# A decoder step's compressed keys and values for the prompt, by pairs of taps and between the token tiles of the last K/V projection

## The diff under test

The compression moves into unit 5, in four steps behind the products of token tiles 1, 2, 4 and 7. Unit 3's transposes become matmuls against every second column of the identity, so that the even and the odd tokens of a tile come to the two halves of the partitions, and ScalarE stores them by tap. One stationary block then holds a pair of taps (contracted over 128 partitions) for both halves of a compressed row, the first 16 tokens and the last 16; 8 such matmuls make the keys' sums and 8 the values'. One matmul against two identities beside each other adds the halves, the second shifted by one row. VectorE makes the position sum by products and reductions of the whole weights of keys or values, and the rotary embedding of the sample rows moves into units 4 and 5. The weights are loaded once unit 5's weights are split; GpSimd's clearing of the diagonal blocks is gone. The first score of attention stands before the last transpose of unit 5.

```diff
+    W1P = sb("w1p", O_RAW, [2, 8, 2, HD])
+    PSM = sb("pos_w1", O_RAW + 2048, [16 * HD])
+    KCB = sb("kcb", O_RAW + 2048, [P])
+    VCB = sb("vcb", O_RAW + 2176, [P])
+    CMB = sb("cmp_mask_bf", O_RAW + 2304, [NT, 64], BF16)
+    PPS = sb("pos_pairs", o_ + 704, [2, 8, 2])
+    PSS = sb("pos_sum", o_ + 128, [2, HD])
+    CMP = sb("cmp_taps", O_F + 6144, [2, 2, 8, 64])
...
+        sp.wait_ge(half_split, halves_plain)
+        for c in range(2):
+            for x in range(2):
+                sp.dma_start(W1P[:, c, :, x, :], a["c_cmp_w1"][0, c, 1024 * x:1024 * x + 1024].rearrange("(j p) o -> p j o", p=P)).then_inc(ld["w1"], 16)
+            sp.dma_start(W2S[:, c], a["c_cmp_w2"][0, c]).then_inc(ld["w1"], 16)
...
-        sp.wait_ge(e("w1_zero"), 2)
-        load_w1(1, ld["w1"])
-        sp.wait_ge(e("w1_zero"), 3)
-        for h in range(2):
-            hp = slice(64 * h, 64 * h + 64)
-            for c in range(2):
-                sp.dma_start(W2B[hp, c, hp], a["c_cmp_w2"][0, c]).then_inc(ld["w1"], 16)
...
-        sp.wait_ge(half_split, halves_plain)
+        sp.wait_ge(e("hid"), 2)
...
-        for c in range(2):
-            pool.wait_ge(w_used, 5 + c)
-            st(nc.gpsimd.memset(W1B[0:64, c, :, 64:128], 0.0))
-            st(nc.gpsimd.memset(W1B[64:128, c, :, 0:64], 0.0), e("w1_zero"))
-        pool.wait_ge(e("kv_done"), 1)
-        st(nc.gpsimd.memset(HKV, 0.0))
-        st(nc.gpsimd.memset(W2B[0:64, :, 64:128], 0.0))
-        st.fire(nc.gpsimd.memset(W2B[64:128, :, 0:64], 0.0), e("w1_zero"))
...
@@ -1117,8 +1098,10 @@
             if u == 3:
                 pe.wait_ge(e("kv_tok"), t)
                 b = tq.acquire(pe)
-                for i in range(2):
-                    last = nc.tensor.transpose(ps[:, 4 + b, P * i:P * i + P], KV[:, t - 1, P * i:P * i + P], ID)
+                for i in range(4):
+                    for par in range(2):
+                        last = mm(ps[64 * par:64 * par + 64, 4 + b, 64 * i:64 * i + 64], lhsT=KV[:, t - 1, 64 * i:64 * i + 64],
+                                  rhs=ID[:, par:P:2], start=True, stop=True)
                 last.then_inc(tq.full, 1)
...
+        def compress(step):
+
+            if step == 0:
+                pe.wait_ge(ld["w1"], 6 * 16)
+                pe.wait_ge(tq.free, tq.p)
+            if step < 2:
+                for j in range(8):
+                    last = mm(ps[:, 4, P * step:P * step + P], lhsT=W1P[:, step, j].rearrange("p x o -> p (x o)"),
+                              rhs=CMP[:, step, :, j, :], start=(j == 0), stop=(j == 7))
+                if step:
+                    last.then_inc(e("hid"), 1)
+            elif step == 2:
+                pe.wait_ge(e("hid_gelu"), 1)
+                pe.wait_ge(e("cmp_sbuf"), 1)
+                mm(ps[0:64, 5, 0:256], lhsT=SH, rhs=HB.rearrange("p a m -> p (a m)"), start=True, stop=True)
+                for c in range(2):
+                    last = mm(ps[0:64, 5, 256 + c:257 + c], lhsT=PSS[:, c], rhs=G[:, GIO + 1:GIO + 2], start=True, stop=True)
+                last.then_inc(e("hid"), 1)
+            else:
+                pe.wait_ge(e("hid_gelu"), 2)
+                for g in range(2):
+                    gc = slice(64 * g, 64 * g + 64)
+                    mm(ps[gc, 4, 256:320], lhsT=W2S[:, 0, :], rhs=HKS[:, 0, gc], start=True, stop=True)
+                    last = mm(ps[gc, 4, 320:384], lhsT=HKS[:, 1, gc], rhs=W2S[:, 1, :], start=True, stop=True)
+                last.then_inc(e("cmp_psum"), 1)
+
         for u in range(3, 6):
             weights(u)
             for t in range(9):
@@ -1157,30 +1166,14 @@
                 last.then_inc(p1.full, 1)
                 if t >= 2:
                     transpose_k(u, t - 1)
+                if u == 5 and t in (1, 2, 4, 7):
+                    compress((1, 2, 4, 7).index(t))
             pe.wait_ge(p1.full, p1.p)
             pe.sem_inc(w_used, 1)
-            transpose_k(u, 8)
-
-        drain(p1, tq, tr)
-        for c in range(2):
-            if c:
-                pe.wait_ge(ld["w1"], (2 + 4) * 16)
-            else:
-                pe.wait_ge(w1_first, w1_before + 32)
...
-            last.then_inc(e("hid"), 1)
-        pe.wait_ge(e("cmp_sbuf"), 1)
-        for c in range(2):
-            last = mm(ps[:, 0, 64 + c:65 + c], lhsT=PBA[:, c, :], rhs=G[:, GIO + 1:GIO + 2], start=True, stop=True)
-        last.then_inc(e("cmp_psum"), 1)
-        pe.wait_ge(e("hid_gelu"), 2)
-        mm(ps[:, 3, 0:P], lhsT=W2B[:, 0, :], rhs=HKV[:, 0, :], start=True, stop=True)
-        mm(ps[:, 3, P:2 * P], lhsT=HKV[:, 1, :], rhs=W2B[:, 1, :], start=True, stop=True).then_inc(e("cmp_psum"), 1)
-        pe.wait_ge(e("cmp_sbuf"), 3)
-
-
+            if u < 5:
+                transpose_k(u, 8)
+
+        drain(p1, tq)
...
         ot_before.append(p1.p)
+        pe.wait_ge(e("cmp_sbuf"), 3)
         scores(0)
+        transpose_k(5, 8)
+        drain(tr)
...
         def k_out(t):
             q = tq.take(act)
-            st(A(KTT[:, 0:2, P * (t - 1):P * t], ps[:, 4 + q, 0:256].rearrange("p (h c) -> p h c", h=2), CP), tq.free)
+            dst = CMP[:, :, :, :, 8 * (t - 1):8 * t].rearrange("p c g j m -> p (c g) m j")
+            st(A(dst, ps[:, 4 + q, 0:256].rearrange("p (x m j) -> p x m j", x=4, m=8), CP), tq.free)
...
                     st.mark(p1.free)
                 if u == 3 and t >= 2:
                     k_out(t - 1)
+                if u == 5 and t == 3:
+                    act.wait_ge(e("hid"), 1)
+                    act.wait_ge(e("cmp_sbuf"), 1)
+                    for x in range(2):
+                        hp = slice(64 * x, 64 * x + 64)
+                        src = ps[hp, 4, 0:256].rearrange("p (a m) -> p a m", m=64)[:, :, x:x + 63]
+                        st(A(HB[hp, :, 0:63], src, CP), e("hid_gelu") if x else None)
+                if u == 5 and t == 6:
+                    act.wait_ge(e("cmp_sbuf"), 2)
+                    for i in range(2):
+                        st(A(HKS[:, i, :], ps[0:64, 5, P * i:P * i + P], ACT.Gelu_apprx_tanh, bias=PB[0:64, i:i + 1]), e("hid_gelu") if i else None)
+                    st(A(CMB, CC[:, 1024:1536].rearrange("p (t c) -> p t c", t=NT), CP))
             if u == 3:
                 k_out(8)
-
-        act.wait_ge(e("kv_done"), 1)
-        st(A(IDB, ID, CP))
-        st(A(CAUS, CC[:, 1536:1664], CP))
-        st(A(EDGE, CC[:, 1664:1792], CP))
-        st(A(CMB, CC[:, 1024:1536].rearrange("p (t c) -> p t c", t=NT), CP))
-        act.wait_ge(e("cmp_sbuf"), 2)
-        for c in range(2):
-            act.wait_ge(e("hid"), c + 1)
-            for h in range(2):
-                hp = slice(64 * h, 64 * h + 64)
-                ins = A(HKV[hp, c, 64 * h:64 * h + NCMP], ps[hp, 1 + c, 0:NCMP], ACT.Gelu_apprx_tanh, bias=PB[hp, c:c + 1])
-                st(ins, e("hid_gelu") if h else None)
+                st(A(IDB, ID, CP))
+                st(A(CAUS, CC[:, 1536:1664], CP))
+                st(A(EDGE, CC[:, 1664:1792], CP))
...
+        tab = G[0:8, GRP:GRP + 128]
+
+        def sample_queries():
+
+            for c in (0, 256):
+                rope(CSR[:, c:c + 256], CS[:, c:c + 256], tab, 4, None, 8)
+
+        def sample_keys():
+
+            rope(CS[:, 768:896], CS[:, 768:896], tab, 2, None, 8)
+            rope(CS[:, 1024:1152], CS[:, 1024:1152], tab, 2, e("cs_roped"), 8)
+
+        def position_sum():
+
+            for par in range(2):
+                hp = slice(64 * par, 64 * par + 64)
+                st(cp(PPS[hp], POST[hp].rearrange("p (c x j t) -> p c j x t", c=2, x=2, j=8)[:, :, :, :, par]))
+            st(V.memset(HB[:, :, 63:64], 0.0))
+            st(tt(SH, ID[:, 0:64], ID[:, 64:128], ADD))
+            v.wait_ge(ld["w1"], 6 * 16)
+            for c in range(2):
+                w3 = PSM.rearrange("p (a o) -> p a o", o=HD)
+                st(tt(w3, W1P[:, c].rearrange("p j x o -> p (j x) o"), bc(PPS[:, c].rearrange("p j x -> p (j x)").unsqueeze(2), [P, 16, HD]), MUL))
+                st(V.reduce_sum(PSS[:, c], PSM.rearrange("p (a o) -> p o a", o=HD), AX))
+            st(V.memset(KCB, 0.0))
+            st(V.memset(VCB, 0.0), e("cmp_sbuf"))
+
+        def position_bias():
+
+            v.wait_ge(e("hid"), 2)
+            st(cp(PB[0:64, :], ps[0:64, 5, 256:258]), e("cmp_sbuf"))
+
+        def compressed():
+
+            v.wait_ge(e("cmp_psum"), 1)
+            for g in range(2):
+                gc = slice(64 * g, 64 * g + 64)
+                st(cp(KCB[gc, gc], ps[gc, 4, 256:320]))
+                st(cp(VCB[gc, gc], ps[gc, 4, 320:384]), e("cmp_sbuf") if g else None)
+
+        compress_steps = {(4, 3): sample_queries, (5, 1): position_sum, (5, 4): sample_keys, (5, 5): position_bias, (5, 8): compressed}
         for u in (4, 5):
             c = 256 * (u - 3)
 
@@ -2083,32 +2123,12 @@
                 rope(KV[:, t - 1, c:c + P], KV[:, t - 1, c:c + P], CC[:, P * (t - 1):P * t], 2, e("k_roped"))
                 if t >= 2:
                     kr_out(t - 1)
```

(83 more changed lines are left out.)

## What the kernel has to compute

```python
CMP_LEN, CMP_STRIDE, C_KV_HEADS, C_DH = 32, 16, 2, 64
def compress(kv_raw, pos_emb, w1, w2):
    B, L = kv_raw.shape[:2]
    n_cmp = (L - CMP_LEN) // CMP_STRIDE + 1
    idx = jnp.arange(n_cmp)[:, None] * CMP_STRIDE + jnp.arange(CMP_LEN)[None, :]
    blk = kv_raw[:, idx] + pos_emb.transpose(1, 0, 2)[None, None, :, :, None, :]
    blk = blk.transpose(0, 1, 3, 4, 2, 5).reshape(B, n_cmp, 2, C_KV_HEADS, CMP_LEN * C_DH)
    hid = jax.nn.gelu(jnp.einsum('bnchi,cio->bncho', blk, w1))
    out = jnp.einsum('bncho,cop->bnchp', hid, w2)
    return out[:, :, 0], out[:, :, 1]
...
h = x * (1.0 + scale[:, None]) + shift[:, None]
aq, af, ai, az, bx, bz, cq, ckv, cg, cz, mg = jnp.split(h @ w_in, splits, axis=-1)
...
kv = ckv.reshape(B, T, 6, C_KV_HEADS, C_DH)   # cmp k, cmp v, slc k, slc v, win k, win v
kc, vc = compress(full[:, :, 0:2], cmp_pos, cmp_w1, cmp_w2)
o_cmp, p_cmp = cmp_attention(q, pos, kc, vc)
```

## Baseline

| what | value |
|---|---|
| time, median of 3 runs | 1936.98 us (1932.56 to 1937.11) |
| the profiled execution: its time, its span | 1933.48 us, 1931.7 us |
| TensorE matmul busy (PE) | 1674.0 us, 87% |
| VectorE busy (DVE) | 956.4 us, 50% |
| ScalarE busy (ACT) | 560.4 us, 29% |
| GpSimd busy (POOL) | 482.3 us, 25% |
| chain that ended last: TensorE, VectorE | 12%, 3% of the span |

### One profiled run, no edit

How to read it: one execution, slowest core, us unless ns; L and a number is a source line. 1 busy time by engine, 2 the same in 40 slices (tenths; PEclk the granted TensorE clock), 3 DMA queues, 4 the chain that set the end, 5 groups by cost and what they waited for, 6 DMA issues and landing times. The chain is left out here.

```text
span 1931.7 us, 30119 instructions
## 1 busy us (share of the span) xinstructions
PE 1674.0 (87%) x11718; PEld 1480.8 (77%) x11718; DVE 956.4 (50%) x1621; ACT 560.4 (29%) x1111; POOL 482.3 (25%) x468
## 2 busy tenths in 40 slices
PE   7899978988886999999898977979778986999797
PEld 3789965666665788888797976969677975899697
DVE  0650466666550222332221594849453365568576
ACT  0312125544431222323111442425231356100000
POOL 2022101000010221211202672737263212124400
PEclk9999959999988999999998987979888997999899
DMA  8401140000005444433233101111021101444322
GB/s 301 140 12 45 23 101 1 1 2 1 2 10 125 124 122 118 112 110 92 70 110 122 41 26 42 48 36 42 24 77 56 48 24 45 155 152 145 133 78 77
DMA packets 166848, 144.57 MB, mean 75 GB/s; under 512 B 55318, under 2 KB 156722, under 8 KB 165810
## 3 DMA queue, kind: packets, MB, share of 16 engines
q1 hardware_dynamic: 157714, 128.90, 22.3%
q10 hardware_dynamic: 8992, 13.74, 2.0%
HBM read 117.32 MB, written 29.40 MB: 76 GB/s over the span
## 5 line engine op out<-in xcount | busy, mean ns | idle before, releaser
L1019 PE MATMUL ps<-w_hi,h_hi 128*128 128x256 f32 x792 | 228.8, 289 | 19.1 <-DVE h_lo L2482 13.7
L1019 PE MATMUL ps<-h_hi,w_hi 128*128 128x344 f32 x648 | 221.9, 342 | 9.7 <-issue 3.0
L1019 PE MATMUL ps<-w_lo,h_hi 128*128 128x256 f32 x792 | 224.5, 283 | 0.0
L1019 PE MATMUL ps<-w_hi,h_lo 128*128 128x256 f32 x792 | 224.2, 283 | 0.0
L1019 PE MATMUL ps<-h_lo,w_hi 128*128 128x344 f32 x648 | 215.3, 332 | 0.0
L1019 PE MATMUL ps<-h_hi,w_lo 128*128 128x344 f32 x648 | 214.7, 331 | 0.0
L1019 PEld LDWEIGHTS ps<-w_hi,h_hi 128*128 128x128 f32 x792 | 151.5, 191 | 20.6 <-issue 14.5
L1019 PE MATMUL ps<-h_hi,wg_hi 128*128 128x344 f32 x432 | 146.7, 340 | 14.9 <-ACT gate_stage L1762 13.6
L901 POOL CAST w_hi<-w_raw 128x1024 fp32r<-128x1024 f32 (+1 forms) x50 | 53.9, 1078 | 405.3 <-DMA w_raw<-in_w_in 176.0
L1019 PEld LDWEIGHTS ps<-w_lo,h_hi 128*128 128x128 f32 x792 | 151.5, 191 | 0.0
L1019 PEld LDWEIGHTS ps<-w_hi,h_lo 128*128 128x128 f32 x792 | 151.5, 191 | 0.0
(11 more groups left out here) (433 smaller groups left out, 3588.2 us busy)
## 6 DMA issues: line engine op xcount, KB each, us to landing
w_raw<-in_w_in SPq DMA_DIRECT2D x46, 512.0 KB, 5.1
sgm<-gate_spill SPq DMA_DIRECT2D x22, 516.0 KB, 6.1
gate_spill<-gate_stage ACTq DMA_DIRECT2D x54, 172.0 KB, 2.5
w_raw<-in_w_in SPq DMA_DIRECT2D x34, 256.0 KB, 3.6
adw<-in_ada_w SPq DMA_DIRECT2D x8, 1024.0 KB, 11.2
pgc<-in_cache_nsa_kv SPq DMA_DIRECT2D x128, 64.0 KB, 2.4
pg<-in_cache_nsa_kv SPq DMA_DIRECT2D x64, 128.0 KB
w_raw<-in_w_branch SPq DMA_DIRECT2D x12, 512.0 KB, 5.0
```

What stands on the lines that cost most here:

```text
L1019: last = mm(out, lhsT=l, rhs=r, start=(i == 0 and j == 0), stop=(i == n - 1 and j == 2))
```

## A guess before measuring

TensorE's order of work was taken as the bound; 35.6 us gained between the stages, less 3.5, 1.3, 4.8 and 1.0 us added in the projection, makes 25 us: 1912 us, range 1904 to 1921.

## Timing with the edit

Change in run time: -1.4%.

The changed kernel took 1908.16 us (median of 4 runs, 1905.87 to 1910.31) beside 1937.05 us for the kernel before (4 runs, 1932.56 to 1942.01): a ratio of 0.9856, interval 0.9831 to 0.988, or 28.9 us less by the medians. In a second batch of runs it took 1911.55 us beside 1935.03 us: 0.9874, interval 0.9842 to 0.9905.

A forecast was written before the change was run, and what follows sets the result against it.

The forecast's parts named there:

- What held the stretch before: Between projection and attention, 38.9 us: 128 tap matmuls, position sums, bias, Gelu and second layer, one waiting for the other.
- The stretch left over: Between the stages after the change: last tile's copy and rope, then four copies of about 0.25 us; gap 3.3 us.
- The pair matmuls: Added inside the projection on TensorE: sixteen matmuls of 128 columns at 0.22 us each, 3.5 us.
- Bias and second layer: Added inside the projection: hidden sum, bias and second layer cost some 1.3 us.
- The matmuls in unit 3 instead of transposes: In the first unit eight 64-column matmuls (0.9 us) replace two transposes (0.3 us) in each of eight tiles: 4.8 us.
- VectorE's backing up: VectorE's new position sum, some 6 us, delays the transposes of one or two tiles in the projection, perhaps 1 us.
- The rest moves as a whole: Attention waits for nothing from outside, so the kernel's end moves by as much as the sum, 25 us.
- The strongest way to a slower kernel: Late pair weights: TensorE stands 20 us before its first step, drops to half clock; about 1942 us, chance of slower 0.03.

## Looking back

### Why the prediction was right

The prediction put the time at 1912 us, in 1904 to 1921 us. The changed kernel took 1908.16 us against 1937.05 us for the kernel before (ratio 0.9856, interval 0.9831 to 0.988), and 1911.55 us in a second batch. **The main cause is that the stretch between the end of the K/V projection and the first score of attention, on which everything behind it waits, fell from 38.7 to 3.1 us, while the projection grew by 11.4 us: the first score came 23.8 us earlier (251.28 instead of 275.06 us).**

- *What held the stretch before.* The prediction named a chain in which taps, sums, bias, Gelu and second layer wait for one another, the second half of the sums released by late weights. Runs of the kernel before with parts left out show that taps and sums lay side by side. With 31 of 32 position-sum steps gone the first score came 1.1 us earlier, so VectorE's 24 us alone were worth almost nothing. With 31 of 32 taps gone as well it came 14.3 us earlier, and then a load held it: TensorE waited until 254.3 us for one semaphore that counts the weights of the values and of the second layer. In the kernel before these loads (first line below) were issued only behind VectorE's rotation of the sample rows, which ended at 244.07 us. The sums did not wait for them, as the prediction had it: they ran without a break from 244.22 to 268.98 us, and the bias waited for their end (second and third line). So fewer taps alone, or earlier weights alone, should have gained little as well; this is read from the trace, and no run did either. The forecast gain did not hang on it, as the change empties the whole stretch.

```profile
244.89 2.15 SPq L671 DMA_DIRECT2D w1b<-in_c_cmp_w  x2
...
257.01 11.97 DVE L2105 SCALAR_TENSOR_TENSOR pba<-w1b,post,pba 128x128 f32<-128x128 f32 x31
...
269.04 1.01 PE L1176 MATMUL ps<-const_g,pba 128*128 128x1 f32 x4 [0.69 <-DVE pba L2105]
```

- *Form or place.* With the whole compression in pairs put back behind the projection, the first score came at 257.75 us and the kernel took 1917.91 us (ratio 0.9904, interval 0.9874 to 0.9934). So 17.3 of the 23.8 us come from the form together with weights that lie ready and the sample rows' rotary embedding, which stayed in units 4 and 5; what each of these is worth was not measured. The other 6.5 us come from the place, which frees 13.4 us between the stages and costs 6.7 us in unit 5.
- *The stretch left over.* Forecast 3.3 us from the end of the last product, measured 3.1 from the copy behind it: the last copy, the rotary embedding (rope) and four copies of 0.22 to 0.23 us.
- *The pair matmuls.* Forecast 3.5 us, measured 3.6, but by luck: two errors cancel. The trace has two records for each of these matmuls: 64 records were 32 taps, not 64, so a tap of 63 columns took 0.43 us at half clock. And the cost was scaled with the columns. A record of 63 columns took 13.91/64 = 0.217 us at clock 0.50, which is 0.109 us at full clock; a record of 128 columns took 1.81/16 = 0.113 us. Twice the columns cost the same. The trace of the kernel before shows it without the halving, too: its first tap records, still at a clock of 1.00, started 0.112 us apart, as the pair records do. Both load a 128x128 block of weights, the old ones (first two lines, the kernel before) and the new ones (third line, the changed kernel); columns are min/median/max in ns:

```profile
L1171 PEld LDWEIGHTS ps<-kt,w1b x128: 187/333/333, 239.0 to 267.8; 128*128 128x128 f32 x128
L1171 PE MATMUL ps<-kt,w1b x128: 287/407/473, 239.0 to 267.9; 128*128 128x63 f32 x128
```

```profile
L1142 PEld LDWEIGHTS ps<-cmp_taps,w1p x32: 188/192/193, 220.5 to 226.9; 128*128 128x128 f32 x32
```

  That the weight load sets the pace is likely from this, but no run changed it alone. The gain of the form on TensorE is then 128 records against 32 at about one price each.
- *Bias and second layer.* Forecast 1.3 us, measured 1.4.
- *The matmuls in unit 3 instead of transposes.* Forecast 4.8 us, measured 4.1. With the two transposes put back unit 3 took 27.85 us instead of 31.92, and the first score came 4.0 us earlier.
- *VectorE's backing up.* This is the term that was sized worst: forecast 1.0 us, measured 1.7 in unit 5 and 0.6 in unit 4, which the sum left out. Without the sums unit 5 took 28.54 us instead of 30.17; that the 0.6 us are the rotation of the sample queries is read from the trace alone. The prediction gave a reduction the price of a product of the same 1,024 elements, 1.2 us; the products took 1.23 us, the reductions 1.96 and 2.00. Each of a reduction's 64 sums runs over 16 elements that lie 64 apart. A reduction of 512 elements in sums over 64 neighbours took 0.69 us in the same trace, as a product of 512 elements did, so the layout is the likely reason, but no run changed it. The Trainium skill, "VectorE: DVE Perf Modes", section "The perf-mode tier table (the rule you actually need)", puts fp32 `tensor_tensor` and `tensor_reduce` at the same 1x; by that rule, as an estimate from the product's 1.23 us, both would take 1.2 us here, and the trace differs, so the measurement decides.
- *The rest moves as a whole*, nearly. The sum of the trace up to the first score is 24.2 us (forecast 25); it lies so near in part by luck, as 0.7 us too much for unit 3 stands against 1.3 us too little for VectorE. The medians gave 28.9 and 23.5 us in the two batches. The stretch from the first score to the end took between 1652.8 and 1664.7 us in eight profiles with the same work in it, 1652.8 and 1657.3 in two of the unaltered changed kernel; its first 110 us ran at granted clocks from 0.88 to 0.95. What goes beyond 24 us lies within this spread. A part of 1 to 1.5 us belongs to the new place of the compression: Exp's table load of 1.28 us stood in front of the first softmax before (279.17 us, after VectorE) and lies under the last rope now (248.66 us), and the first scores took 1.13 us instead of 2.08. From the first score to the ninth Exp over a tile `pr` 11.7 to 12.9 us pass in the four profiles with the compression between the tiles, and 13.3 to 14.3 us in the four with it behind unit 5. In the total of a few runs the spread hides it.
- *The strongest way to a slower kernel* was late weights. They were issued from 191.9 us on with a median of 3.8 us to landing, and the first pair matmul came at 220.6 us without a wait.

The clock is part of the stretch. Before, TensorE ran at 0.56 of its full clock between the stages. It stood for 1.6 and 0.65 us after unit 5, ran taps at 1.00 for 1.9 us, and fell to half clock (1.2 GHz) by 241.0 us, in the middle of the taps of the keys; from 241 to 275 us the granted clock is 0.50. Waits alone do not explain that: from 254.4 to 268.3 us, in the taps of the values, TensorE was busy for 13.87 of 13.90 us, still at 0.50. Inside unit 5 the pair matmuls ran at 1.00. The Trainium skill, "TensorE: Matmul & The Clock Gate", section "What's actually happening", says that the throttled state is the default and that activity releases it; unit 5 agrees, with 1.00 over its 30.17 us, but the taps of the values, busy at 0.50 throughout, do not, and there the measurement decides. What kept the clock down in them no run shows.

### What to carry to other kernels

Here a chain of small steps on several engines between two full stages cost 38.7 us, the last 34 of them at half the clock, and cutting one engine's part out of it gained 1.1 us, as another's ended within a microsecond. In such a place, shorten all of them, load their weights ahead, and then place the steps between the tiles of the stage in front. Price what moves into a full stage at its measured pace, and look at what it delays on the second engine. Before taking a difference of a few microseconds from two medians, compare the same unchanged stretch in several profiles.

### What was not expected of the hardware

- A reduction of 1,024 elements into 64 sums, each over 16 elements that lie 64 apart, took 1.86 to 2.00 us, 1.5 to 1.6 times the product of the same size (1.23 us).
- A float32 matmul record against a 128x128 block cost the same for 63 as for 128 moving columns: at full clock both started 0.112 us apart.
- TensorE stayed at half clock through 13.9 us of unbroken 63-column taps, while the pair matmuls of 128 columns ran at full clock, also when all 32 records stood behind unit 5 (3.81 us).
- The same work behind the first score varied by 12 us between executions, 1652.8 to 1664.7 us, with the granted clock of its first 110 us between 0.88 and 0.95.
